# A decoder block on eight cores: the moments at which w_in, the third x tile and two quarters of fc1 are asked for

**Trace summary.** The page is one execution under the profiler, slowest core; times in us unless marked ns, Lnnn a source line. Parts: engine busy times, 40 slices in busy tenths (PEclk is TensorE's granted clock), DMA queues, the critical chain, the costliest instruction groups (busy, mean ns, idle before and its releaser), DMA issues.

```text
span 1365.4 us, 26919 instructions; the slowest of 8 cores (1359.6 to 1365.4 us)
## 1 busy us (share of the span) xinstructions
PE 1282.1 (94%) x8878; PEld 854.9 (63%) x8878; DVE 714.5 (52%) x1910; ACT 514.0 (38%) x1123; POOL 358.4 (26%) x360
## 2 busy tenths in 40 slices
PE   5793698999999999999999999999999999999996
PEld 1362455767667676767676676767676766767674
DVE  1347731646464655556464746555464647465421
ACT  1112222435253534434352535344343525353321
POOL 0000233434333223232222222222322222222231
PEclk9896699999999999999999999999999999999998
DMA  9899999989788575535353443435353534433353
GB/s 245 204 268 284 220 168 147 182 158 174 165 180 190 131 194 157 169 109 157 122 173 122 127 168 124 155 124 171 108 157 123 170 125 127 167 124 124 124 171 107
DMA packets 89755, 219.03 MB, mean 160 GB/s; under 512 B 5906, under 2 KB 6162, under 8 KB 85780
## 3 DMA queue, kind: packets, MB, share of 16 engines
q1 hardware_dynamic: 72180, 174.16, 39.5%
q0 software_dynamic: 17440, 43.16, 20.2%
HBM read 235.29 MB, written 25.17 MB: 191 GB/s over the span
## 4 chain that ended last, share of the span: by engine, by line
PE 90%; DMA 6%; DVE 3%; issue 1%; ACT 0%; DVEq 0%; POOL 0%; SPq 0%; ACTq 0%; POOLq 0%
PE ps L480 32%; PE ps L600 32%; PE ps L460 7%; PE ps L434 4%; PE ps L440 4%; PE ps L424 4%; DMA fc2buf<-w_fc 3%; PE ps L409 2%; DMA w_in_sb<-w_in 2%; PE ps L502 2%; DMA fc_sb<-wada 1%; DVE fc_sb L924 1%; PE ps L496 1%; PE ps L448 0%; PE ps L525 0%
## 5 line engine op out<-in xcount | busy, mean ns | idle before, releaser
L480 PE MATMUL ps<-fc2buf,hid 128*128 128x512 bf16 x2048 | 484.4, 381 | 11.6 <-DMA fc2buf<-w_fc 11.6
L600 PE MATMUL ps<-hP,fc_sb 128*128 128x256 bf16 x4096 | 486.8, 274 | 4.2 <-ACT hP L625 4.2
L383 POOL TENSOR_TENSOR hid<-rl 128x512 bf16<-128x512 f32 x256 | 274.1, 1071 | 778.3 <-ACT rl L724 772.9
L600 PEld LDWEIGHTS ps<-hP,fc_sb 128*128 128x128 bf16 x4096 | 400.8, 98 | 90.3 <-issue 5.4
L480 PEld LDWEIGHTS ps<-fc2buf,hid 128*128 128x128 bf16 x2048 | 200.2, 98 | 204.5 <-issue 15.7
L724 ACT ACTIVATE rl<-ps 128x512 f32<-128x512 f32 x256 | 153.3, 599 | 366.1 <-PE ps L600 364.6
L625 ACT ACTIVATE hP<-ps,mc 128x128 bf16<-128x128 bf16 x256 | 92.7, 467 | 63.5 <-PE ps L409 49.0
L460 PE MATMUL ps<-w_out_sb,yT 128*128 128x512 bf16 x512 | 115.9, 379 | 0.1
L876 DVE TENSOR_TENSOR tmp<-ps,gp 128x512 f32<-128x512 f32 x32 | 22.1, 692 | 132.6 <-ACT junk L680 132.6
L680 ACT ACTIVATE junk<-ps 128x512 bf16<-128x512 f32 x64 | 38.2, 597 | 138.4 <-PE ps L460 137.4
L460 PEld LDWEIGHTS ps<-w_out_sb,yT 128*128 128x128 bf16 x512 | 49.9, 98 | 61.1 <-issue 1.4
(11 more groups left out here) (94 smaller groups left out, 1013.0 us busy)
## 6 DMA issues: line engine op xcount, KB each, us to landing
fc2buf<-fc2s SPq DMA_DIRECT2D x200, 512.0 KB, 3.9
fc2buf<-w_fc POOLq DMA_DIRECT2D x56, 512.0 KB, 8.2
xb<-x SPq DMA_DIRECT2D x16, 1024.0 KB, 6.0
out<-xb SPq DMA_DIRECT2D x32, 512.0 KB, 6.3
fc_sb<-wada SPq DMA_DIRECT2D x12, 1024.0 KB, 27.0
fc_sb<-wadb SPq DMA_DIRECT2D x10, 1024.0 KB, 20.3
fc_sb<-w_fc POOLq DMA_DIRECT2D x4, 2048.0 KB, 26.0
fc2s<-fc2buf SPq DMA_DIRECT2D x16, 512.0 KB, 6.5
```

The source lines that it names most:

```text
L383: e.tensor_tensor(out=hid[:, jp % 3, :], in0=rl[:, jp % 2, :], in1=rl[:, jp % 2, :], op=ALU.mult).then_inc(S["g_hid"], 1)
L480: ins = e.matmul(ps[:, 2 * s + hf, :], lhsT=hid[:, jp % 3, jj * T + s * 128:jj * T + (s + 1) * 128], rhs=fc2buf[:, sl, jj, hf * 512:(hf + ...
L600: ins = e.matmul(ps[:, FB[jp % 2], jj * T:(jj + 1) * T], lhsT=fc1_sb[:, fc1_home(jp // 4), k, (j % 8) * 128:(j % 8 + 1) * 128], rhs=h2T[:, ...
```

**Starting point.**

| what | value |
|---|---|
| time, median of 3 | 1364.13 us |
| profiled execution, its own time | 1367.18 us |
| span of its slowest core (core 1) | 1365.4 us |
| PE busy | 1282.1 us, 94% of the span |
| chain that ended last: PE, DMA, DVE, issue | 90%, 6%, 3%, 1% |
| GpSimd's DMA queue (q0), share of 16 engines | 20.2%, 43.16 MB |
| SyncE's DMA queue (q1), share of 16 engines | 39.5%, 174.16 MB |
| an fc1 quarter (2048 KB), issue to landing, median | 26.0 us |
| an fc2 slab from the input (512 KB), median over all | 8.2 us |

**Reference program.**

```python
# x: (8, 4096, 1024) float32, c: (8, 1024); D_MODEL 1024, D_FF 4096
mod = jax.nn.silu(c) @ w_ada + b_ada
shift1, scale1, gate1, shift2, scale2, gate2 = [m[:, None, :] for m in jnp.split(mod, 6, axis=-1)]

h = rms_norm(x, norm1_pre) * (1.0 + scale1) + shift1
z = h @ w_in                                               # 1024 -> 1536
y_a = spatial_gating(z[..., :1024], w_spatial, b_spatial, ln_v_gain, ln_v_bias)
y_b = multiscale_pool(z[..., 1024:], w_pool, b_pool, pool_scale)
mix = jnp.concatenate([y_a, y_b], axis=-1) @ w_out
x = x + gate1 * rms_norm(mix, norm1_post)

h = rms_norm(x, norm2_pre) * (1.0 + scale2) + shift2
f = jnp.square(jax.nn.relu(h @ w_fc1)) @ w_fc2             # 1024 -> 4096 -> 1024
x = x + gate2 * rms_norm(f, norm2_post)
```

**Change tried.** Three requests for data move. GpSimd asks for w_in when 4 blocks of w_ada are done, not 6. SyncE asks for x tile 2 after the load of gp2, at slab 13 of tile 0 in its program, and the first norm of tile 2 moves on ScalarE and VectorE from the end of tile 0 to slab 2 of tile 1. GpSimd asks for fc1 quarter 2 behind slab 4 (after `hid` 2) and for quarter 3 behind slab 7 (after `hid` 5).

```diff
@@ sync_program
             for j in range(4):
                 sp_late(e, 2, j)
-            sp_x_load(e, 2)
             e.wait_ge(S["d_gb"], 1)
             e.dma_start(out=gp2[:], in_=n2pb_d[:, :]).then_inc(S["l_g2"], 16)
@@ sync_program, tile loop
-                    if jp == 6 and i > 0 and i + 2 < NT:
+                    if jp == (6 if i > 0 else 13) and i + 2 < NT:
                         sp_x_load(e, i + 2)
@@ gpsimd_program
-            e.wait_ge(S["p_ada"], 6)
+            e.wait_ge(S["p_ada"], 4)
@@ gpsimd_program, tile loop
                     elif n == 1:
                         pool_slab(e, 2)
                         pool_slab(e, 3)
-                        pool_fc1(e, 2)
-                    if n == 3:
-                        pool_fc1(e, 3)
+                    if n in (2, 5):
+                        pool_fc1(e, 2 if n == 2 else 3)
@@ act_mix, stage 13
-                        e.wait_ge(S["a_sq1"], 2 * i + 4)
+                        e.wait_ge(S["a_sq1"], 4 if i < 2 else 2 * i + 4)
@@ scalar_program, tile loop
+                    if i == 1 and jp == 2:
+                        act_mix(e, 2, 1)
                     if i + 1 < NT:
                         act_mix(e, i + 1, stage(i, jp))
-                    if jp == 12 and i + 2 < NT:
+                    if jp == 12 and 0 < i < NT - 2:
                         act_mix(e, i + 2, 1)
@@ vector_program, tile loop
+                    if i == 1 and jp == 2:
+                        dve_mix(e, step, 2, 1)
                     if i + 1 < NT:
                         dve_mix(e, step, i + 1, stage(i, jp))
-                    if jp == 14 and i + 2 < NT:
+                    if jp == 14 and 0 < i < NT - 2:
                         dve_mix(e, step, i + 2, 1)
```

**After the run.** Change in run time: -0.26%.

| what | before | after |
|---|---|---|
| time, median | 1363.27 us (9 runs) | 1359.51 us (9 runs) |
| ratio, 95% interval | | 0.9974 [0.9965, 0.9983] |
| profiled execution, span of its slowest core | 1365.4 us | 1357.8 us |

The change gains 0.26%, some 3.5 us, where 13 were forecast. One execution of each kernel was slow (1419 and 1542 us), and the ratio leaves both out. The profiled executions differ by 7.6 us because the one of before was itself some 4 us long (1367.18 us by its own clock); the traces show where time moves, and the ratio says how much.

A forecast was written before the change was run, and what follows sets the result against it. The prediction held that only the first 220 us could change, as TensorE is full afterwards. Gains of 8 us (w_in), 4 us (fc2 slabs) and 1 us (slab 0) sum to 13 us, giving 1351 us, between 1343 and 1361 us.

The forecast's parts named there:

- Where the time is decided: Whole kernel: only the first 220 us can change; from there TensorE is full in both kernels, so leads reach the end.
- w_in, 8 us forecast: Prologue: w_in's request moves 9.5 us ahead, cutting TensorE's 11.5 us wait; 8 us counted, and later work follows.
- a cap of 9: Prologue: the other operand, hP, is ready at 61.5 us, which caps w_in's gain near 9 us.
- The quarters and slab 0, 5 us forecast: Tile 0: fc2 slabs ahead of fc1 quarters 2 and 3 gain 4 us, half of 7.6; slab 0 gains 1 us.
- The 1 us for slab 0: Tile 0, slab 0: 1 us gained because the x tile no longer disturbs it as early.
- The x tile and its norm, no cost forecast: Tiles 0 and 1: x tile 2 moves only some 5 us; its norm costs tile 1 nothing that TensorE sees.
- The way it might have ended slower: Tile 0, slabs 8 and 12: TensorE waits for later quarters 2 and 3, giving 1370 us; slower by over 2%: 0.02.

**Why the prediction was wrong.**

The forecast was 1351 us, from three gains (8 us for asking for w_in earlier, 4 for putting fc2 slabs ahead of two fc1 quarters in GpSimd's queue, 1 for slab 0) and no cost. The kernel took 1359.5 us. What it gained is w_in's: with w_in's request moved and nothing else it was 5.3 us faster than before (ratio 0.9961), while the whole change is 3.5 us faster (0.9974). The new order of the quarters adds nothing that can be measured, and the moved norm takes about 2 us back. Of the 9.5 us that were missing, 2.7 are w_in's, 4.6 the slabs', and 2.2 those of the x tile and its norm.

**Where the time is decided: right in the main.** The forecast had only the first 220 us change, because TensorE was to be full from there on. From tile 2 on, at some 330 us, the two traces do keep a constant distance (6.3 to 6.6 us, median of the cores). But tile 1 isn't full in the kernel after: the moved norm makes TensorE wait at 248 us, and on the slowest core an fc2 slab is waited for 1.7 us at 311 us.

**w_in, 8 us forecast, 5.3 measured: the term was too large.** The request moved by 9.9 us (median of the cores: 46.9 to 37.0 us) but the landing by only 5.8 (68.4 to 62.6). The forecast took 1 us off a cap of 9 for sharing the DMA engines with the last w_ada blocks; of the 9.9 us the sharing took some 4. That all the work behind w_in would follow was right: the kernel after is 5.7 us ahead at the start of tile 0's FFN. Before, w_in was asked for when the first eight w_ada blocks had landed (on core 1 at 48.1 us, the last of them at 45.6). SyncE's queue (q1), which brings w_ada, from 36 to 48 us in the kernel before (packets, MB, share of the 16 engines):

```profile
q1 hardware_dynamic: 650, 3.33, 83.8%
```

and both queues in the same stretch of the kernel after, w_in in GpSimd's (q0):

```profile
q1 hardware_dynamic: 564, 2.78, 68.1%
q0 software_dynamic: 297, 0.61, 32.6%
```

The engines were 84% busy in the 12 us into which the request moved, so there was room for a sixth of them, and now they are full for about the same bytes: w_in gets a third of them, and w_ada less than before. w_in comes in two halves. On core 1 their time from request to landing, the first half's at the left and the second's at the right, was before

```profile
DMA to landing us min/median/max: 11.4/16.3/21.1
```

and after

```profile
DMA to landing us min/median/max: 15.2/19.3/23.3
```

As medians of the cores the first half took 15.7 us instead of 10.5, and the second landed 9.6 us behind it instead of 10.8. The Trainium skill says in "DMA: Bandwidth & Descriptors", section "Rules for kernel authors", that spreading transfers over several issuing engines doesn't help bandwidth, as they all run on the same 16 DMA engines. The trace agrees: w_in in GpSimd's queue and w_ada in SyncE's had 32.6% and 68.1% of them, and w_in took 25.6 us instead of 21.5 (medians, first request to last landing). No run moved w_in's request without this sharing, so the split of the 4 us is read from the traces alone.

Part of the gain is that the cores come closer together, since the metric is the slowest core. The 8 cores start tile 0's FFN between 145.1 and 148.2 us before and between 140.8 and 141.6 after. Over the executions behind the ratio of w_in alone, the slowest core gains 5.2 us and the median core 2.9.

**The quarters and slab 0, 5 us forecast, about 0.4 measured: this is the step that failed.** fc1's weights come in four quarters of 2 MB and fc2's in slabs of 512 KB, all through GpSimd's one queue in tile 0, and the change puts quarter 2 behind one slab more and quarter 3 behind two. The prediction saw that the queue has to bring the same megabytes with engines that are nearly full, and still counted half of the 7.6 us that TensorE had waited for slabs 4 and 6. Those waits went (1.6 and 5.0 us, medians of the cores), and one of 3 to 8 us at slab 8 came (median 4.7). With w_in and the quarters moved and nothing else, the kernel was 0.4 us faster than with w_in alone, which is inside the noise. GpSimd's queue alone fills the engines there; its share from 183 to 210 us, before:

```profile
q0 software_dynamic: 1069, 4.43, 101.0%
```

and after:

```profile
q0 software_dynamic: 1436, 4.58, 104.0%
```

That is 4.43 and 4.58 MB in 27 us. The queue is full, and the order only chose which transfer was late. With quarter 3 put behind slab 9 the wait went to slab 12's own fc1 (4.6 us) and the time stayed (ratio 0.9970). With half of quarter 3 not loaded the wait was down to 0.6 us and the kernel gained 7.1 us on the change. The 1 us for slab 0 rested on the x tile; slab 0's wait was 4.1 us before and 3.4 to 3.7 in all the variants (medians of the cores), whether the x tile was moved or not.

**The x tile and its norm, no cost forecast, about 2 us measured.** That the x tile would move by only some 5 us, because nothing in SyncE's program holds it, was right: on the slowest core it was asked for at 142.4 us instead of 144.5, while the slabs' requests had moved 7.6 us ahead, and it landed at 158.9 us (before at 166.0), ahead of the stretch where TensorE waits for slab 8. But "its norm costs tile 1 nothing that TensorE sees" was wrong. At slab 2 of tile 1 the norm falls between tile 0's last steps on VectorE, and the transposes of tile 2 need its result two slabs later. The chain of the kernel after, 240 to 252 us:

```profile
240.36 1.15 ACT junk L634 x2
...
243.10 2.07 DVE xb L1054 x3
...
248.58 1.16 ACT hbf L618
...
249.98 1.05 PE ps L407 x16
```

The squares are done at 242.7 us, VectorE is busy with tile 0's residual (L1054) until 245.2, then comes the chain of small steps for the root, and TensorE stands from 248.4 to 250.0. Before, that work was done at the end of tile 0, where it held TensorE up on no core. With the norm alone left there the wait was on no core either. In the traces the two slabs around the wait take 13.17 us with the norm moved and 11.33 with it in place, so it costs 1.8 us; without the x tile and norm moved at all the kernel took 2.2 us less than the whole change.

**The way it might have ended slower didn't come.** The forecast feared that quarters 2 and 3, asked for later, would hold up fc1 at slabs 8 and 12. They were not late in the change; TensorE met no wait for their data. Asked for two slabs later still, quarter 3 was late by 4.6 us (median of the cores).

That the time lies inside the stated range, 1343 to 1361 us, says little for the sum: one of its three gains came, in part, and a cost that it did not have.

**What to carry to other kernels.**

Before a transfer is moved ahead of or behind another, read the DMA share of the stretch. Here, where the engines were full, order only moved the wait, while fewer bytes, or a transfer started in a stretch that had some idle share, gained time. An earlier request was worth less than its lead: 9.9 us ahead into engines that were 84% busy brought the landing 5.8 us ahead. Work that is moved off a crowded place must be followed to who needs its result: here two slabs and a busy VectorE stood between.

**What the runs showed of the hardware.**

A wait cost more than its length where TensorE's clock fell in it. Stretches of the kernel after on core 1: from, to and length in us, then busy time (and number of instructions) of PE, PEld, DVE, ACT and POOL, granted clock, DMA share, GB/s:

```profile
203.70:207.90 4.20, 0.04 (x1) 0.00 (x0) 0.00 (x0) 0.60 (x1) 1.03 (x1) 0.90 1.09 160
208.00:211.40 3.40, 3.40 (x9) 1.17 (x10) 0.00 (x0) 0.00 (x0) 0.00 (x0) 0.50 1.04 163
211.50:214.40 2.90, 2.90 (x18) 2.08 (x16) 0.00 (x0) 0.00 (x0) 0.76 (x1) 0.58 1.22 174
...
248.40:249.90 1.50, 0.00 (x0) 0.00 (x0) 0.79 (x2) 1.32 (x2) 0.00 (x0) 1.00 1.02 266
250.00:254.00 4.00, 4.00 (x39) 3.11 (x40) 2.21 (x9) 3.53 (x10) 1.75 (x2) 1.00 1.10 175
```

After the 4.2 us for slab 8 the granted clock was 0.50, the 1.2 GHz level, and then 0.58: the next fc2 slab took 3.57 us and the fc1 slab 2.97, where both take 1.73 to 1.75 at full clock, so 3.1 us more were lost. After the 1.5 us for hbf the clock stayed at 1.00. The 4.2 and the 3.1 us make 7.3, which fits the 7.1 us that the kernel gained when half a quarter less was loaded and slab 8's wait went.

GpSimd's queue, which converts float32 to bfloat16 on the way, filled the engines with few bytes: 4.43 and 4.58 MB in 27 us at 101 and 104% of them, 164 and 170 GB/s of bfloat16 (an estimate from the two types is 328 and 340 GB/s of float32 read). SyncE's queue, which brings w_ada unconverted, brought 3.33 MB in 12 us, 278 GB/s, at 84%.
